# Sparse attention with pairs of equal length first, and two PSUM bank pairs for the indexer's dots until a tile is attended

**Profile.** The page is one execution under the profiler, slowest core; times in us unless marked ns, Lnnn a source line. Parts: engine busy times, 40 slices in busy tenths (PEclk is TensorE's granted clock), DMA queues, the critical chain, the costliest instruction groups (busy, mean ns, idle before and its releaser), DMA issues. The chain is left out here.

```text
span 7110.7 us, 110044 instructions
## 1 busy us (share of the span) xinstructions
PE 6278.2 (88%) x36942; PEld 3870.9 (54%) x36942; DVE 4287.4 (60%) x9694; ACT 4095.1 (58%) x6376; POOL 1767.2 (25%) x4391
## 2 busy tenths in 40 slices
PE   6999998888999999999999999787999599999960
PEld 2888886223454444444444455574555377777640
DVE  1555555377898999999999997554666511111127
ACT  0555554478899999999999998322333122222225
POOL 0111110222212333333333332101111133333335
PEclk9999999588999999999999999978999699999985
DMA  6111111000000000000000000233333388888888
GB/s 216 43 42 49 46 44 31 8 4 4 6 6 6 7 7 9 9 9 9 9 5 6 12 8 7 105 124 98 100 103 103 114 337 327 333 335 336 322 314 305
DMA packets 283522, 703.88 MB, mean 99 GB/s; under 512 B 105461, under 2 KB 151541, under 8 KB 242324
## 3 DMA queue, kind: packets, MB, share of 16 engines
q0 software_dynamic: 69408, 432.04, 16.4%
q1 hardware_dynamic: 210464, 252.99, 10.9%
q10 hardware_dynamic: 3190, 13.05, 0.5%
HBM read 559.38 MB, written 138.74 MB: 98 GB/s over the span
## 5 line engine op out<-in xcount | busy, mean ns | idle before, releaser
L1088 DVE TENSOR_SCALAR_CACHE_REDUCE at_junk<-at_key,at_thr 128x448 int8<-128x448 f32 (+53 forms) x990 | 1497.9, 1515 | 148.7 <-POOL at_thr L853 118.8
L887 ACT ACTIVATE at_junk<-at_key,at_thr 128x64 int8<-128x64 f32 (+46 forms) x990 | 1101.6, 1115 | 86.2 <-POOL at_thr L853 70.2
L1146 DVE CUSTOM_DVE_ANT_0 at_sm<-at_pS,at_drop 128x512 f32<-128x512 f32 (+3 forms) x1152 | 723.3, 642 | 140.8 <-PE at_pS L975 139.0
L975 PE MATMUL at_pS<-keep_KT,at_q 64*128 64x512 f32 (+3 forms) x2304 | 619.3, 615 | 73.7 <-DVE at_mx L1146 70.6
L1006 PEld LDWEIGHTS at_pT<-keep_ident,at_sm 128*128 128x128 f32 x4224 | 463.7, 143 | 401.5 <-issue 373.5
L986 PE MATMUL at_pD<-keep_IKT,at_iq 32*128 32x512 f32 (+3 forms) x2272 | 659.0, 658 | 13.3 <-ACT at_relu L911 12.5
L936 ACT ACTIVATE at_pt_sb<-at_pT 128x1024 f32<-128x1024 f32 (+2 forms) x576 | 547.5, 951 | 164.0 <-PE at_pT L1006 162.8
L911 ACT ACTIVATE at_relu<-at_pD 128x1024 f32<-128x1024 f32 (+3 forms) x568 | 541.3, 953 | 174.5 <-PE at_pD L986 171.9
L843 POOL TENSOR_SCALAR at_kk<-at_cnt_act 128x1 f32<-128x1 f32 x960 | 230.1, 240 | 1525.6 <-ACT at_junk L887 1429.0
L1006 PE MATMUL at_pT<-keep_ident,at_sm 128*128 128x128 f32 x4224 | 596.7, 283 | 3.2 <-DVE at_out L1175 2.2
L1017 PE MATMUL at_pO<-at_pt_sb,keep_V 128*64 128x128 f32 x8448 | 594.3, 281 | 0.7 <-DVE at_oT L1159 0.7
(11 more groups left out here) (441 smaller groups left out, 10466.6 us busy)
## 6 DMA issues: line engine op xcount, KB each, us to landing
scratch_ys<-ex_y SPq DMA_DIRECT2D x98, 512.0 KB, 2.7
scratch_x<-mx_x SPq DMA_DIRECT2D x33, 512.0 KB, 6.4
scratch_h<-mx_h SPq DMA_DIRECT2D x33, 512.0 KB, 2.6
cb_x<-scratch_x SPq DMA_DIRECT2D x33, 512.0 KB, 5.4
pj_x<-in_x_prompt SPq DMA_DIRECT2D x32, 512.0 KB, 3.4
mx_x<-in_x_prompt SPq DMA_DIRECT2D x32, 512.0 KB, 5.7
out_y_prompt<-cb_out SPq DMA_DIRECT2D x32, 512.0 KB, 4.5
scratch_qT<-pj_qT SPq DMA_DIRECT2D x33, 384.0 KB, 2.5
```

The source lines that it names most:

```text
L887: e.activation(junk[:, used(t, at.start, at.stop)], src[:, at], ACT.Sign, bias=bias, scale=-1.0, accum_out=cA[:, x:x + 1]).then_inc(sem("c ...
L975: last = e.matmul(pS[:, kv, 0:w], Q[rows, t % 4, p, :], KT[rows, c * CUT:c * CUT + w], start=True, stop=True)
L1088: e.tensor_scalar(junk[:, used(t, 0, N)], src[:, 0:N], value, None, ALU.is_ge, ALU.add, accum_out=cD[:, x:x + 1]).then_inc(sem("found", t), 1)
L1146: e.tensor_tensor_reduce(sm[:, kv, at:at + w], pS[:, kv, 0:w], drop[:, half(t), used(t, c * CUT, c * CUT + w)], -HD ** -0.5, -NEG, ALU.add ...
```

**Starting point.**

| what | value |
|---|---|
| median of three runs | 7119.47 us |
| span of the profiled execution | 7110.7 us |
| TensorE busy | 6278.2 us (88%) |
| VectorE busy | 4287.4 us (60%) |
| ScalarE busy | 4095.1 us (58%) |
| GpSimd busy | 1767.2 us (25%) |
| mean granted TensorE clock | 0.935 |

**Reference program.**

```python
def indexer_scores(iq, iw, ik):
    dots = jnp.einsum('nqhd,nsd->nqhs', iq, ik).astype(jnp.float32) * IDX_HEAD_DIM ** -0.5
    return jnp.einsum('nqh,nqhs->nqs', iw.astype(jnp.float32), jax.nn.relu(dots))
...
    def block(args):
        qb, iqb, iwb, qpos = args
        scores = indexer_scores(iqb, iwb, ik)
        scores = jnp.where((key_pos[None, :] <= qpos[:, None])[None], scores, -jnp.inf)
        _, idx = lax.top_k(scores, n_sel)
        valid = idx <= qpos[None, :, None]
        return selected_attention(qb, gather_rows(k, idx), gather_rows(v, idx), valid)
```

**Change tried.** The order of tiles now begins, after tiles 0 and 1, with four pairs ([16, 14] to [19, 11]), then come the single tiles 31 to 28, then the other pairs, to which [27, 3] has been added; [15] and [2] still end it. There is one step fewer. Tiles 0 and 1 are attended together with the first pair, in stage 5; until then nothing is attended. Dots up to the end of stage 4 (their number is TWO) alternate between pD and pS, and wait for the Relu of the dot before last instead of the last. Fills in that time write to pT and wait for no Relu. The masks of tiles 0 and 1 move into a buffer of their own.

```diff
+causal = sb("at_causal", [P, P]); early = sb("at_early", [P, 3 * P], BF16)
...
-        STEPS = [[0], [1], [3], [27], [31], [30], [29], [28], *([30 - x, x] for x in range(4, 15)), [15], [2]]
+        STEPS = [[0], [1], *([30 - x, x] for x in (14, 13, 12, 11)), [31], [30], [29], [28], *([30 - x, x] for x in (3, 4, 5, 6, 7, 8, 9, 10)), [15], [2]]
...
+        attended = lambda k: STEPS[k - 3] if k > 5 else STEPS[0] + STEPS[1] + STEPS[2] if k == 5 else []
...
-            attend = [(t, p, c) for t in (STEPS[k - 3] if 3 <= k else []) for p in range(G) for c in range(CH(t))]
+            attend = [(t, p, c) for t in attended(k) for p in range(G) for c in range(CH(t))]
...
+            if k == 4:
+                RAMP = base + B
             base += B
+        TWO = sum(len(beat.get("dot", [])) for beat in beats[:RAMP])
+        bank = lambda n: n % 2 if n < TWO else 0
...
-                    e.activation(r[:, n % 3, :, 0:w], pD[:, :, 0:w], ACT.Relu).then_inc(s["relu"], 1)
+                    e.activation(r[:, n % 3, :, 0:w], (pS if bank(n) else pD)[:, :, 0:w], ACT.Relu).then_inc(s["relu"], 1)
...
+                    if n == 0:
+                        e.wait_ge(s["relu"], TWO)
                     for kv in range(NKV):
...
-                    wait(e, s["relu"], n)
+                    wait(e, s["relu"], n - 1 if n < TWO else n)
...
-                        last = e.matmul(pD[:, k, 0:w], IQ[rows, ...
+                        last = e.matmul((pS if bank(n) else pD)[:, k, 0:w], IQ[rows, ...
...
                 def keep_busy(columns, dotted):
                     if columns < 32:
                         return
-                    wait(e, s["relu"], dotted)
+                    if dotted >= TWO:
+                        wait(e, s["relu"], dotted)
                     for at in range(0, columns, CUT):
-                        e.matmul(pD[:, 0, 0:min(CUT, columns - at)], ident, KT[:, 0:min(CUT, columns - at)], start=True, stop=True)
+                        e.matmul((pD if dotted >= TWO else pT)[:, 0, 0:min(CUT, columns - at)], ident, KT[:, 0:min(CUT, columns - at)], start=True, stop=True)
```

More of the change, by code:

```diff
@@ L650, in phase_attend @@
         key = sb("at_key", [P, 2, SEQ]); junk = sb("at_junk", [P, SEQ], mybir.dt.int8); mark = sb("at_mark", [P, SEQ], BF16); runs = sb("at_runs", [P, SEQ], BF16); drop = sb("at_drop", [P, 2, SEQ], BF16)
-        flips = sb("at_flips", [P, CUT], I32); causal = sb("at_causal", [P, P])
+        flips = sb("at_flips", [P, CUT], I32); causal = sb("at_causal", [P, P]); early = sb("at_early", [P, 3 * P], BF16)
         sm = sb("at_sm", [P, NKV, RING * CUT]); PTs = sb("at_pt_sb", [P, 2, NKV, CUT])
@@ L810, in _ @@
                 for k in range(2, NSTEP + 3):
-                    for t in STEPS[k - 4][-1:] if k >= 4 else []:
+                    for t in STEPS[k - 4][-1:] if k >= 6 else []:
                         store(t)
@@ L817, in _ @@
                             load_q(t)
-                    for t in STEPS[k - 3][:-1] if k >= 3 else []:
-                        store(t)
+                    if k >= 5:
+                        for t in attended(k)[:-1]:
+                            store(t)
                 store(PT - 1)
@@ L985, in dots @@
                         rows = slice(32 * j, 32 * j + 32)
-                        last = e.matmul(pD[:, k, 0:w], IQ[rows, t % 4, hh, :, :].rearrange("p g n -> p (g n)"), IKT[rows, c * CUT:c * CUT + w], start=True, stop=True)
+                        last = e.matmul((pS if bank(n) else pD)[:, k, 0:w], IQ[rows, t % 4, hh, :, :].rearrange("p g n -> p (g n)"), IKT[rows, c * CUT:c * CUT + w], start=True, stop=True)
                     last.then_inc(s["dot"], 1)
@@ L1066, in _ @@
                     e.tensor_scalar(wm[:, :, j, :], IW[:, 0:PT, :], blk[:, j:j + 1], None, ALU.mult).then_inc(s["wm"], 1)
-                ch.link(e.memset(drop[:, 1, 0:P], 0.0))
+                ch.link(e.memset(early[:, P:2 * P], 0.0))
                 for t in range(2):
-                    ch.link(e.tensor_copy(drop[:, t, t * P:(t + 1) * P], causal[:, :]))
+                    ch.link(e.tensor_copy(early[:, 2 * t * P:(2 * t + 1) * P], causal[:, :]))
                 def fresh_keys(t, c):
@@ L1145, in read_logits @@
                         e.wait_ge(s["kept"], t - 1)
-                    e.tensor_tensor_reduce(sm[:, kv, at:at + w], pS[:, kv, 0:w], drop[:, half(t), used(t, c * CUT, c * CUT + w)], -HD ** -0.5, -NEG, ALU.add, ALU.min,
+                    gone = drop[:, half(t), used(t, c * CUT, c * CUT + w)] if t >= 2 else early[:, t * P:t * P + w]
+                    e.tensor_tensor_reduce(sm[:, kv, at:at + w], pS[:, kv, 0:w], gone, -HD ** -0.5, -NEG, ALU.add, ALU.min,
                                            mx[:, pair(t, p) % 2, kv, c:c + 1]).then_inc(s["ttr"], 1)
```

**Outcome.** Change in run time: -1.4%.

The kernel takes 7015.49 us (median of 4 executions, 7005.55 to 7024.45) against 7119.27 us before (4 executions): a ratio of 0.9862, interval 0.984 to 0.9884. The two profiled executions have spans of 7003.8 and 7110.7 us, 106.9 us apart.

The account below looks back on a forecast made before the run. Nothing is saturated in the opening, where waits lose about 159 us. Less 60 still lost (37 in the first step, 23 in the next two), about 100 us come back: 7020 us, 6970 to 7075 in 8 of 10 cases.

Parts of the forecast that it names:

- 159 us lost in the opening, of which 100 come back: 7020 us: Opening, first 440 us: mean work of 258 us would need 281 at share 0.918; 159 lost, less 60 still lost.
- Dot and Relu overlap: Opening: with one bank pair a dot (2.08 us) and its Relu (1.02) take turns; the change was to overlap them.
- The first step at 55 to 65 us: First step, 36 dots and nothing to search: about 1.53 us per dot with half a weighted sum; 37 us lost.
- TensorE gets its full clock because it no longer stops: Opening: TensorE stops during Relus, its clock at 0.50; if no longer stopped, it was to get its full clock.
- The next two steps at 230 us, 23 of them lost: Two steps after the first, searching pairs without attending: estimated 230 us at 10% below the later share, 23 lost.
- Two chains fill each other's gaps: Opening: a lone tile's threshold chain leaves VectorE idle for 78.6 us; in pairs, each chain was to fill the other's gaps.
- The waits taken out of the fills: Opening: the change was to take the waits out of the fills; no size of its own was given.
- The way to the slower side, half clock in the whole opening: TensorE at half clock through the opening: 3.05 us per dot, some 150 us more, near 7170 us; slower had 0.07.

**Why the prediction was right.**

The opening is the first four stages (five in the kernel before), in which the pipeline fills. In the first stage the indexer's 36 dots of the first pair of tiles run with nothing to search or attend beside them; the next two stages search a pair each; fills are TensorE's matmuls without use.

The main cause of the 104 us is the second bank pair in the first stage. With it two dots run side by side and take one turn with their Relus instead of two, and TensorE gets its full clock. With the dots put back on one bank pair and all else left as changed, that stage took 122 us at a granted clock of 0.50 (1.2 GHz), in place of 62 us at 0.93, and the kernel 7092.32 us, a ratio of 0.9965 to the kernel before where the whole change has 0.9862. That is 1.03% or 73 us of 7119.27, of which the first stage shows 60. The clock is not that of one execution: its mean over the kernel was 0.949 to 0.952 in all four executions of the changed kernel, and 0.939 to 0.944 in all ten with one bank pair.

- **159 us lost in the opening, of which 100 come back: 7020 us.** The median is 7015.49. The opening shrank from 620 to 512 us, the rest stayed at 2608 and 2604. That the total is so close is in part luck. Reckoned as the forecast did it, over the whole opening, 173 us were lost before (620 less a mean busy time of 410.7 over 0.918) and 44 are lost now (512 less 429.2 over 0.918): 128 came back. But some 20 us of that are taken up by work that moved from the rest into the opening, and the rest, with a mean busy time of 2338.4 us in place of 2360.2, got only 4 us shorter.
- **Dot and Relu overlap.** In the first stage they hardly do: dots run beside Relus for some 4 of the 35.7 us of Relus. What overlaps is two dots, done in 1.14 us together, and the second Relu with the weighted sum. Nor had TensorE stopped in every Relu before: the timeline of the kernel before has a weighted sum (1278.25, 1.94 us) beside a Relu (1278.37, 1.02 us).
- **The first step at 55 to 65 us.** It took 62. The sum behind it was wrong in both terms, and they cancelled: a dot was counted at 1.04 us of full clock after the one before it, but two dots run side by side, 1.14 us for both; and the weighted sum was counted without a wait, but TensorE waits 1.16 us for the first of the two Relus before it. A pair takes 3.29 us where 3.06 (twice 1.53) were counted.
- **TensorE gets its full clock because it no longer stops.** The clock came, at 0.93 over the first stage, but that reason fell, on both sides. In the changed kernel TensorE still stops, busy 44.61 of 62 us. With one bank pair and fills in the gaps it was busy 137.88 of 140 us, and the clock stayed at 0.50.
- **The next two steps at 230 us, 23 of them lost.** They took 110 and 132 us, and nothing was lost: VectorE and ScalarE are busy 450.07 of twice 242 us there, a share of 0.93 where later the mean share before was 0.918.
- **Two chains fill each other's gaps.** This was told as if it brought a part of its own, beside the dots' banks. The order alone, with the late first attending, brought nothing (7120.53 us, ratio 1.0003): it puts 36 dots alone at the front, and at 0.50 of the clock with turns these took 124 us in place of 62, which used up what the pairs saved later. The old order with two bank pairs and free fills had a ratio of 0.9907 (0.9881 to 0.9932), so on top of them the order brings 0.45%, 32 us, with intervals that just touch. With single tiles ahead of the pairs the ratio was 0.9953, 65 us worse than the change.
- **The waits taken out of the fills.** This was named without a price of its own. With two bank pairs and fills that wait, the kernel took 7050.48 us (ratio 0.9905, 0.988 to 0.9931): the free fills bring 31 us, again with intervals that just touch, and mostly in stages 3 and 4 (130 and 148 us become 110 and 132). The clock there was 0.96 and 0.94 with the waits, so it is not the reason. A waiting fill holds up what stands behind it: 43.1 us of TensorE's queue, and, it seems, 28.3 us of VectorE's wait for the threshold.
- **The way to the slower side, half clock in the whole opening.** Its own terms make 180 us more than the forecast, and not the 150 it names (110 for the first step and 72 times 5, against 60 and 230). In none of the profiles did the clock stay low beyond the first stage of the new order; with one bank pair and free fills it was 0.50 in that stage and 0.93 in the next. A first stage at half clock is what it came to, about 60 us.

How the gain of the two bank pairs divides into clock and overlap was not measured. An estimate from rows: two dots with turns at half clock take 7.07 us, with turns at full clock about 4.5 (twice a dot of 1.13 and a wait of 1.12), side by side at half clock about 5.1 (2.12 to the first Relu, 1.13 to the weighted sum, 1.86 to the next dots), side by side at full clock 3.29. For 18 pairs that is 127, 81, 92 and 59 us, so the clock has between half and two thirds of it, by which of the two is counted first. The executions of the kernel whose first stage was filled with matmuls point to a large part for the clock: two of ten had a mean clock of 0.953 and 0.951 and took 7029.15 and 7040.32 us, the other eight 0.940 to 0.944 and a median of 7091.15. No trace shows where those two had it. Why the clock comes with two bank pairs stays open.

**What to carry to other kernels.**

Price an order of tiles by what its first stage does alone: here the better order was worth nothing until that first stage was cheap, then 32 us. A filler matmul that waits is not free even where its engine has time: here the matmuls behind such fills waited 43.1 us, and taking the waits out was worth 31; give fills a bank that nothing else uses at the time. And move counting passes out of the stages that are saturated and into those that have room: 99 passes more in the saturated part went with 39.7 us more of VectorE there.

**What the runs showed of the hardware that was not expected.**

Two dots, one in the upper and one in the lower two 32-row groups of TensorE, with different bank pairs as targets, took no longer than one alone, at either clock: 2.09 us for both (1243.68 to 1244.71 + 1.06) where one alone took 2.08 at 0.50, and 1.14 us for both at 1.00 (1261.67 to 1262.22 + 0.59) where one alone took 1.13. All rows are of the changed kernel.

```profile
1243.68 1.22 PE L994 MATMUL at_pD<-keep_IKT,at_iq 32*128 32x512 f32 x2 [0.58 <-ACT at_wcol L886]
1243.69 1.23 PE L994 MATMUL at_pS<-keep_IKT,at_iq 32*128 32x512 f32 x2
...
1244.71 1.06 PE L994 MATMUL at_pS<-keep_IKT,at_iq 32*128 32x512 f32 x2
...
1246.88 2.08 PE L994 MATMUL at_pD<-keep_IKT,at_iq 32*128 32x512 f32 x4 [1.11 <-ACT at_relu L917]
...
1303.81 1.13 PE L994 MATMUL at_pS<-keep_IKT,at_iq 32*128 32x512 f32 x4
```

The Trainium skill's "TensorEngine Tiling (Array Packing)", section "Key Properties", says that tiles operate independently and that different tiles can run matmuls in parallel, and "Gotcha 1: PSUM Pressure" that row tiles write to different PSUM banks; the trace agrees, with starts 0.01 us apart (1261.67 and 1261.68).

The clock did not follow TensorE's busy time. In the changed kernel it rose between 1252 and 1256, while TensorE still had gaps:

```profile
1244.00:1248.00 4.00, 2.89 (x12) 0.70 (x8) 0.00 (x0) 1.94 (x2) 2.04 (x4) 0.50 0.19 29
1248.00:1252.00 4.00, 4.00 (x20) 0.72 (x16) 0.00 (x0) 1.02 (x1) 0.00 (x0) 0.50 0.44 95
1252.00:1256.00 4.00, 2.80 (x20) 0.50 (x16) 0.14 (x1) 2.54 (x3) 0.00 (x0) 0.86 0.24 36
```

From 1244 to 1256 TensorE is busy 9.69 of 12 us, and the clock goes from 0.50 to 0.86. In the kernel with the filled first stage it stayed at 0.50 with 137.88 us busy of 140. The former runs two dots side by side and the latter does not; whether that is the reason was not tried. It is not the only way up: with one bank pair and free fills, where no two dots run side by side, the clock was 0.93 in the stage after, TensorE busy 108.69 of 114 us.
